# VectorE's order in the input projections: convolution and forget chain behind the third modulation sum, rotations behind the query, the fifth sum last

**Profiler page.** The page is one execution under the profiler, slowest core; times in us unless marked ns, Lnnn a source line. Parts: engine busy times, 40 slices in busy tenths (PEclk is TensorE's granted clock), DMA queues, the critical chain, the costliest instruction groups (busy, mean ns, idle before and its releaser), DMA issues.

```text
span 2516.3 us, 26389 instructions
## 1 busy us (share of the span) xinstructions
PE 2358.8 (94%) x10608; PEld 1407.4 (56%) x10608; DVE 925.1 (37%) x1976; ACT 353.5 (14%) x717; POOL 31.5 (1%) x54
## 2 busy tenths in 40 slices
PE   6999999999899999999998999988889989988986
PEld 5878698458678697457654333333377543333332
DVE  5244544544544455122754111111145531111113
ACT  1211111001120110011342111111100021111111
POOL 0100000001000000000000000000000000000000
PEclk9999999999899999999998999999989989999999
DMA  8644878756247688632035999999874359999996
GB/s 306 251 162 166 318 252 281 289 178 227 84 173 288 225 301 286 232 134 84 1 144 225 409 428 428 428 428 429 364 257 176 116 227 429 429 428 429 429 429 272
DMA packets 160899, 700.91 MB, mean 279 GB/s; under 512 B 6064, under 2 KB 15536, under 8 KB 135216
## 3 DMA queue, kind: packets, MB, share of 16 engines
q1 hardware_dynamic: 158512, 691.36, 69.9%
q0 software_dynamic: 2304, 8.39, 0.9%
HBM read 694.48 MB, written 5.24 MB: 278 GB/s over the span
## 4 chain that ended last, share of the span: by engine, by line
PE 74%; DMA 19%; DVE 3%; ACT 2%; issue 1%; SPq 1%; DVEq 0%; ACTq 0%
PE banks L614 72%; DMA ring<-in_exp_w_down_dram 19%; DMA ring<-in_w_ada_dram 1%; ACT UT L1408 1%; PE banks L751 0%; DVE acc L1751 0%; PE banks L683 0%; ACT arena L1615 0%; SPq L2574 0%; DVE X L1856 0%; DVE arena L2206 0%; DVE arena L2199 0%; PE banks L1157 0%; SPq L2648 0%; PE banks L998 0%
## 5 line engine op out<-in xcount | busy, mean ns | idle before, releaser
L614 PE MATMUL banks<-ring,arena 128*64 128x512 f32 (+2 forms) x3776 | 976.2, 593 | 77.6 <-DVE arena L2206 29.2
L614 PE MATMUL banks<-UT,ring 128*128 128x256 f32 (+1 forms) x3568 | 726.4, 362 | 6.0 <-ACT UT L1408 3.0
L614 PEld LDWEIGHTS banks<-ring,arena 128*64 128x64 f32 (+1 forms) x3776 | 360.6, 147 | 657.3 <-issue 617.3
L614 PEld LDWEIGHTS banks<-UT,ring 128*128 128x128 f32 x3568 | 617.4, 192 | 89.8 <-issue 15.4
L1778 DVE SCALAR_TENSOR_TENSOR acc<-ring,cact,acc 128x512 f32<-128x512 f32 x280 | 212.7, 760 | 9.9
L2198 DVE TENSOR_TENSOR arena<-arena,banks 128x512 f32<-128x512 f32 x32 | 34.0, 1063 | 441.1 <-PE banks L614 441.1
L1588 ACT ACTIVATE arena<-banks 128x512 f32<-128x512 f32 (+1 forms) x96 | 65.2, 679 | 798.4 <-PE banks L614 759.3
L614 PE MATMUL banks<-arena 64*128 64x512 f32 (+5 forms) x768 | 151.1, 442 | 5.0 <-ACT arena L1455 2.8
L614 PEld LDWEIGHTS banks<-arena 64*128 64x128 f32 (+2 forms) x768 | 73.5, 175 | 83.7 <-issue 68.8
L2206 DVE TENSOR_TENSOR arena<-banks,acc 128x512 f32<-128x512 f32 x32 | 22.1, 692 | 208.6 <-PE banks L614 208.6
L614 PE MATMUL banks<-ring,XN 128*128 128x512 f32 (+1 forms) x192 | 72.9, 539 | 0.0
(11 more groups left out here) (242 smaller groups left out, 1378.7 us busy)
## 6 DMA issues: line engine op xcount, KB each, us to landing
ring<-in_exp_w_gate_dram SPq DMA_DIRECT2D x64, 2048.0 KB, 22.1
ring<-in_exp_w_up_dram SPq DMA_DIRECT2D x64, 2048.0 KB, 25.2
ring<-in_exp_w_down_dram SPq DMA_DIRECT2D x64, 2048.0 KB, 17.1
ring<-in_w_in_dram SPq DMA_DIRECT2D x26, 2048.0 KB, 14.1
ring<-in_mod_w_dram SPq DMA_DIRECT2D x24, 2048.0 KB, 8.1
ring<-in_w_ada_dram SPq DMA_DIRECT2D x20, 2048.0 KB, 8.5
ring<-in_w_up_dram SPq DMA_DIRECT2D x16, 2048.0 KB, 8.2
ring<-in_w_down_dram SPq DMA_DIRECT2D x16, 2048.0 KB, 7.9
```

The source lines that it names most:

```text
L614: return nc.tensor.matmul(o, lhs, rhs, start=start, stop=stop)
```

**Starting point.**

| what | before |
|---|---|
| time, median of 3 (lowest, highest) | 2518.83 us (2517.06, 2518.84) |
| the profiled execution: its time; its span | 2518.36 us; 2516.3 us |
| busy: TensorE, VectorE, ScalarE | 2358.8, 925.1, 353.5 us |
| the chain of waits that ended last, shares | TensorE 74%, DMA 19%, VectorE 3%, ScalarE 2% |
| TensorE's longest wait between 569 and 740 us | 9.5 us, for the last operation of the forget chain |
| TensorE's waits for VectorE at the same place of the first layer | none listed between 50 and 230 us |
| granted clock, first layer, 113.7 to 121.0 us | 1.00 |
| granted clock, second layer, 630 to 639, 639 to 650, 649.4 to 660.4, 660.4 to 667 us | 1.00, 0.64, 0.55, 1.00 |

**Reference program.**

```
ada = (cond_act @ w_ada + b_ada)[:, None, :]
...
u = layer_norm(x) * (1 + sc1) + sh1
proj = u @ w_in + b_in
(p_in, c_b, c_c, c_h, mq, mk, mv, fq, fk, fv, f_logit, gate_logit) = jnp.split(
    proj, _in_split_points(), axis=-1)

y_pool = pool_mixer(p_in, w_pool, pool_scale)
y_conv = short_conv_mixer(c_b, c_c, c_h, conv_w)      # c_b * conv3(c_c * c_h)
q_m = apply_partial_rotary(to_heads(mq, MOBA_HEADS), cos, sin)
k_m = apply_partial_rotary(to_heads(mk, MOBA_HEADS), cos, sin)
y_moba = from_heads(moba_attention(q_m, k_m, to_heads(mv, MOBA_HEADS)))
log_f = jax.nn.log_sigmoid(f_logit.astype(jnp.float32)).transpose(0, 2, 1)
y_fox = from_heads(forgetting_attention(to_heads(fq, FOX_HEADS), to_heads(fk, FOX_HEADS),
                                        to_heads(fv, FOX_HEADS), log_f))
```

**Change tried.** In the code that both hybrid layers run on VectorE, the convolution and the forget chain now stand directly behind the third sum. Behind them come the fourth sum, the second query, the rotations and the fifth sum with its flush. Nothing is added or taken away.

```
                 beside("in", l, 1)
                 query(("in", l, 2, 0), PR[:, 8:10], b[:, 8:10])
                 beside("in", l, 2)
-                query(("in", l, 3, 1), PR[:, 12:14], b[:, 14:16])
-                beside("in", l, 3)
-                beside("in", l, 4, flush="last")
-
                 wait_evicted(dve, ("in", l, 0, 1))
                 wait_evicted(dve, ("in", l, 1, 1))
                 link(V.tensor_tensor(tmpV, PR[:, 4:6, :], PR[:, 6:8, :], ALU.mult))
...
                 V.tensor_tensor(Y[:, 2:4, :], Y[:, 2:4, :], PR[:, 2:4, :], ALU.mult).then_inc(conv_ready, 1)
-                if l == 0:
-                    dve.wait_ge(trig_ready, 1)
-                for n in range(2):
-                    rotate(("rope", l, n), PR[:, 8 + 2 * n:10 + 2 * n, :], trig[:, 0, :], trig[:, 1, :], tmpV, roped)
-
                 dve.wait_ge(softplus_ready, l + 1)
...
                 V.tensor_scalar(fg[0:4, 3, :], fg[0:4, 2, :], -1.0, None, ALU.mult).then_inc(cum_ready, 1)
+                beside("in", l, 3)
+                query(("in", l, 3, 1), PR[:, 12:14], b[:, 14:16])
+                if l == 0:
+                    dve.wait_ge(trig_ready, 1)
+                for n in range(2):
+                    rotate(("rope", l, n), PR[:, 8 + 2 * n:10 + 2 * n, :], trig[:, 0, :], trig[:, 1, :], tmpV, roped)
+                beside("in", l, 4, flush="last")
 
                 dve.wait_ge(pool_ready, l + 1)
                 forget_bias(l)
```

**Predicted.** TensorE was taken to bound the kernel where the change acts. About 9.5 us of removed wait plus 4.7 us of returned clock made 14.2 us off 2518.8, so 2504.6 us, range 2501.5 to 2510.

**After the run.** Change in run time: -0.43%.

The changed kernel takes 2507.27 us (median of 6 runs, 2506.56 to 2507.83), the kernel before 2518.31 us in the same comparison (6 runs, 2517.06 to 2518.84). The ratio is 0.9957, 95% interval 0.9947 to 0.9968: 11.0 us or 0.43% faster. The profiled execution took 2507.01 us, its span is 2504.9 us against 2516.3 us. TensorE is busy for 2358.5 us against 2358.8 us, so over the whole span it is TensorE's idle time that became shorter.

A forecast was written before the change was run, and what follows sets the result against it.

The forecast's parts named there:

- a clock that stays low: Case where TensorE's granted clock stayed low despite the change: 2509.3 us would be left.
- The wait: TensorE's 9.49 us standstill before the second layer's forget bias, until VectorE's cumulative sum ends; forecast about 9.5 us less.
- VectorE's 18.40 idle microseconds: VectorE's idle time ahead of the second query, second layer; the change was to fill it, starting at 603.4 us.
- The clock: Second layer, forget bias to end of first gate product: 11.07 us to shrink toward first layer's 6.40, returning 4.7 us.
- the hole: TensorE's 9.49 us standstill before the second layer's forget bias; said to cost clock too, 0.55 from 649.4 to 660.4 us.
- The first layer was to stay as it is: In the first layer TensorE never waited for this code, so nothing changes there.
- The gain was to reach the end undiminished: Behind the hole only TensorE and loads it releases follow, so the gain should reach the end: 14.2 us.
- VectorE's times: Second layer: forget chain ends near 614 us, fourth sum near 620, rotations near 628, fifth sum near 634.
- the wait for the softplus: On VectorE in the second layer, the moved forget chain waits some 9 us for the softplus.
- 3.2 us of convolution: On VectorE in the second layer, the moved convolution starts at 603.4 us and takes about 3.2 us.
- The feared way to slower: Late softplus or weights hold VectorE's moved chain; rotations end near 655 us, giving 2525 us; chance of slower 0.02.

**Why the prediction was right, and where it missed.**

The forecast was 2504.6 us, 14.2 us less than before, in a range of 2501.5 to 2510; 2507.27 us were measured, 11.0 us less. The measured time lies between the forecast and the 2509.3 us that the prediction named for a clock that stays low.

**The wait, forecast 9.5 us: right, and the main cause.** TensorE stood still for 9.49 us in the second layer, in front of the forget bias, because VectorE had to compute its fifth modulation sum and sit out the flush behind it (a wait for TensorE until 639.02 us) before it came to convolution, rotations and forget chain, which ended at 649.23 us. After the change the chain ends at 613.63 us and the rotations at 627.55 us, and TensorE goes from the pooling product into the forget bias without idle time. From the start of the pooling product to the end of the first gate product the trace shows 21.64 us before and 10.67 us after: 10.97 us of the 11.4 us between the two profiled spans.

**What of the reordering does it: argued too widely.** The prediction said that the change works by filling VectorE's 18.40 idle microseconds ahead of the second query. With the fifth sum and its flush alone moved behind the forget chain, that idle time stayed, and the same stretch took the same 10.67 us. With everything moved but the fifth sum and its flush put back ahead of the rotations, TensorE waited 3.67 us again and the stretch took 15.37 us. What counted was to have neither the fifth sum nor its flush ahead of what TensorE waits for. In the kernel before, the sum's own operations took some 6 us and the flush's wait for TensorE 4.38 us of VectorE's time there; only the two together exceed the wait of 9.49 us.

**The clock, forecast 4.7 us: mis-sized, 1.4 us came.** This is the step that failed. The prediction put the low granted clock (0.55 from 649.4 to 660.4 us) down to the hole, and expected 6.40 us from the forget bias to the end of the first gate product, as in the first layer. It was 11.07 us before and 9.66 us after. The 1.4 us are nearly all the forget bias, which took 3.75 us before and 2.47 us after, as most of it now ran ahead of the fall; the gate product kept 5.89 of its 6.03 us. The clock fell without any hole: between 640.5 and 641 us, while TensorE was busy in every window, running since 637.55 us 128 x 1 column products, the 64-row pooling products and the 4-row forget bias. With the hole the clock was low from about 642 to 659 us, without it from about 641 to 647 us; so the hole was not the only thing with which it falls. The first layer was a poor yardstick: its clock happened to stay at 1.00 in this profile. With TensorE's column products moved ahead of the last value product, the first layer's products in front of the gate product were unchanged, and its clock fell to 0.5 from 117.9 to 121.4 us.

The Trainium skill, "TensorE: Matmul & The Clock Gate", section "What's actually happening", says that a hardware block sets TensorE's clock by how busy the engine has recently been. The kernel before agrees in that the clock fell in the hole; in the kernel after, the measurement is that it fell with the engine's row busy throughout, so the busy column of the profile does not tell when.

**The rest: right but for one size.** The first layer was to stay as it is, and there the same stretch took 7.41 us before and 7.40 us after. The gain was to reach the end undiminished, as only TensorE's own work and loads that it releases follow: from the end of the first gate product to the end of the span it was 1855.75 us before and 1855.81 us after. That it agrees to 0.1 us is in part luck, as the same stretch took between 1852.3 and 1856.5 us in the six variants that were tried. VectorE's times came out (forget chain done at 613.63 us, rotations at 627.55 us, forecast near 614 and 628), but the wait for the softplus was 5.08 us and not some 9 us; the forecast's 3.2 us of convolution and 9 us of wait from 603.4 us on do not add up to its own 614 us. The feared way to slower, a late softplus or late weights that hold the moved chain, did not come near: the rotations were done 12 us before TensorE came to the forget bias.

**Open.** Why the clock falls at one such place and not at another is not settled. It fell in both layers with TensorE's column products moved away from the small products, in the second alone with the pooling product moved up, and in the first alone with the forget bias moved up; each is one profiled execution.

**What to carry to other kernels.**

Look in an engine's order for a wait on the engine that is waiting for it, and put that wait, with the work that nobody needs next, behind what the other engine needs; here moving one block, 6 us of work with a wait of 4.38 us behind it, shortened the place by the whole 10.97 us. Don't price the clock by another stage that happened to run at full clock: in the trace, ask what TensorE would do in place of the hole, and give the clock's return a chance instead of a certainty.

**What the runs showed of the hardware that was not expected.**

The granted clock fell to half with TensorE busy without a break, during small products, and identical products in one order ran at 1.00 in one kernel and at 0.5 in another (the first layer's first gate product took 3.72 us in the changed kernel and 5.41 us with TensorE's column products moved, of which the first layer has none). With the fifth sum alone moved, four executions took 2507.04, 2501.34, 2508.48 and 2501.66 us at mean granted clocks of 0.986, 0.988, 0.985 and 0.988: the two at the lower clocks are 5.4 to 7.1 us longer, half of the effect that was studied or more. Only the first of the four was profiled, so where the others kept or lost their clock is not shown.
